# Modulation weights in slabs of whole k blocks with a detour through DRAM rows, a packed narrow block, norms in column halves, and low halves in four pieces

## The chip, the core and the metric

One core of a Trainium2 chip runs the whole program. The metric is the device time of one execution in microseconds (us). The core has a matrix engine (PE, TensorE), a vector engine (DVE), a scalar engine (ACT), a general engine (POOL, GpSimd) and a queue engine (SP, SyncE); ACT and SP issue transfers between DRAM and the on-chip memory SBUF, and the matrix engine writes into eight PSUM banks of 128x512 float32.

## What is computed

Two layers over 256 tokens of width 1024. Everything is float32. In each layer six rows of 1024 numbers, the *modulation*, are made from the conditioning vector c; they shift, scale and gate.

```python
c_act = jax.nn.silu(c)
for layer in range(2):
    mod = c_act @ w_ada[layer] + b_ada[layer]          # (1, 6 * 1024)
    sh1, sc1, gt1, sh2, sc2, gt2 = split(mod, 6)
    h = rms(x, g_mix[layer]) * (1 + sc1) + sh1
    x = x + gt1 * token_mixers(h, w_in, ..., w_br, w_mg, w_o)
    h = rms(x, g_ffn[layer]) * (1 + sc2) + sh2
    f = swiglu(h, w1_d, w3_d, w2_d) if layer == 0 else moe(h, w_router, w1_e, w3_e, w2_e)
    x = x + gt2 * f
return rms(x, g_final)
```

`token_mixers` projects h with `w_in` (1024 x 5152), runs three linear-attention branches (A: gated DeltaNet, whose triangular solve is done in six *levels* of doubling blocks; B: mLSTM; C: GLA), normalises and gates each branch, and merges them: `merged = sum over g of sigmoid(h @ w_mg[g] + b_mg[g]) * (branch[g] @ w_br[g])`, then `merged @ w_o`. `moe` is a top-2 choice out of eight experts.

## The kernel before

All weights stream from DRAM in *slabs* of 1 MB (128 partitions x 4 x 512 float32). `Schedule` and `schedule()` write down one list of slabs and one list of *jobs* (one use of one PSUM bank), and all engines walk these lists in order. SP loads slab n into slot n % 4 of the `ring` (L520), after the slab that stood there four places earlier was released.

A weight slab is used as two parts, so that the product keeps float32 precision: ACT copies it to the rounded *high half* (L1177, `wsplit<-ring`), POOL subtracts to get the *low half* (L623, one `tensor_tensor` over 128x2048), and PE multiplies high x high, low x high and high x low: 24 matmuls of 512 columns for a slab, 16 with the high half, 8 with the low half. `wsplit` has three slots. PE waits for each half on its own. A weight slab's ring slot is released by its low half. In the expert stage the low halves are DVE's work (L2129).

The modulation slabs ("ada") are not split. `mod_products` multiplies them as they lie in the ring: for one piece (0 to 5) and one half hf of its columns there are two slabs, each with four k blocks of 512 columns; block kk goes to rows 32 kk to 32 kk + 31 of a bank, so a bank ends with four partial sums. `take_part` (DVE, L1600) copies the bank to `late`, `mod_rows` (PE) multiplies it with the constant matrix `sum32` to add the four row groups and spread the sum over all partitions, and `add_mod` (DVE) adds it to a row of `b_ada` that was loaded in advance. A `mod_rows` waits for the `take_part` on DVE. An ada slab's slot is released by PE.

Where the modulation stands in the order of a layer:
- pieces 0 and 1 (shift and scale of the mixer) ahead of everything, then `gain` (L1584: `(1 + scale) * g_mix`), `normalise` (L1590 and L1580, whole rows of 1024 columns of each of the two token tiles), four transposes into `hT`, the narrow product of `wsm` (L671, `bank<-hT,wsm`, 32 outputs from eight k blocks) and then the first slab of `w_in`;
- pieces 3 and 4, half by half, in solve levels 1 to 4, behind the `X` product of token tile 1 and ahead of the second slab of the `w_in` group that runs beside that level;
- pieces 2 and 5 (the two gates) between the group `zC` and the first `mg` group, where SP's list also holds their eight slabs ahead of the first `w_mg` slab.

The root mean square: ACT squares four 128x512 pieces with a running sum (L1207), adds two sums per tile (L1210), takes Ln and then Exp of -0.5 times it (L1198, L1199, each with a table load of its own), and DVE waits for that. `small_loads` (L1216) issues 19 transfers on ACT's queue at the head of each layer: whole rows, the convolution taps (turned by PE into `cols`), and the narrow columns of `w_in` and of the router straight from the big matrices, in runs of 8 or 16 numbers. DVE's first use of anything waits for `small_landed` of all 19. At the head of layer 1 ACT waits for x before it issues them.

## Time and profile before

| what | us |
|---|---|
| median of 3 runs (lowest, highest) | 2178.07 (2173.68, 2181.68) |
| the profiled execution: its own time | 2175.69 |
| the profiled execution: span of its instructions | 2173.9 |
| PE busy | 1957.3 (90%) |
| POOL busy | 565.1 (26%) |
| expert stage, 1176 to 2140 us | 964 |

Read it by stage, since the shares of the whole mix a stage that PE fills (the experts) with stages in which engines wait for each other. Layer 0 runs to about 678 us (head to 67, projections to 159, levels to 246, scan to 301, entry of the merge to 336, merge to 441, w_o and second norm to 488, dense FFN to 678), layer 1's mixer to about 1109, routing to 1176, then experts. The chain of work that ended last is 79% PE, 10% DVE, and has some 30 us on ACT's queue, all in two places.

### The profile page before, as it was taken

What the parts mean: (1) busy time and instruction counts of PE and PEld (TensorE: products, weight loads), DVE (VectorE), ACT (ScalarE), POOL (GpSimd) and SP (SyncE); (2) the same over time, 40 slices, a digit from 0 to 9 for tenths busy, and PEclk for the clock granted to TensorE, in tenths of its full rate; (3) what the DMA queues carried; (4) which work ended last, traced back from release to release, by engine and by line L of the source; (5) the groups of instructions that cost most, each with busy time, mean ns of one, the idle gap of its engine ahead of it and who ended that gap; (6) DMA issues with size and microseconds to landing.
All of it is one profiled execution on the core that took longest, in us unless ns stands there. A gap on an engine that the chain in (4) does not pass through costs nothing.

```text
span 2173.9 us, 25372 instructions
## 1 busy us (share of the span) xinstructions
PE 1957.3 (90%) x10023; PEld 1598.1 (74%) x10023; DVE 1394.8 (64%) x1304; ACT 1140.8 (52%) x991; POOL 565.1 (26%) x200
## 2 busy tenths in 40 slices
PE   3899879969996699988987999999999999999993
PEld 0788767848884598775865888888888888888882
DVE  1567572550001466764446888888888888888884
ACT  2352214434431353314426777777777777777773
POOL 4345208847872353405850000000000000000000
PEclk8899989989998799999997999999999999999997
DMA  8335427534547434508635999999999999999991
GB/s 278 113 131 183 147 98 280 191 110 157 192 156 245 126 130 142 207 20 291 202 126 196 372 373 371 362 381 372 376 350 365 382 366 372 361 383 372 378 365 69
DMA packets 153046, 548.37 MB, mean 252 GB/s; under 512 B 18588, under 2 KB 21448, under 8 KB 109912
## 3 DMA queue, kind: packets, MB, share of 16 engines
q1 hardware_dynamic: 137136, 527.47, 65.9%
q10 hardware_dynamic: 15208, 17.11, 2.5%
q0 software_dynamic: 576, 2.10, 0.3%
q8 instruction: 82, 1.34, 0.2%
q14 instruction: 44, 0.36, 0.0%
HBM read 541.39 MB, written 5.24 MB: 251 GB/s over the span
## 4 chain that ended last, share of the span: by engine, by line
PE 79%; DVE 10%; ACTq 3%; ACT 2%; issue 2%; DMA 2%; POOL 1%; DVEq 0%; POOLq 0%
PE bank L671 77%; DVE work L1580 4%; ACTq L1216 2%; PE bank L675 2%; POOL wsplit L623 1%; DVE work L1675 1%; DMA brt<-in_b_router_dram 1%; ACT wsplit L1177 1%; DVE work L1590 0%; DMA ring<-in_w_mg_dram 0%; DVE xs L1580 0%; DVE hT L1580 0%; DVE mod L1584 0%; DVE st L1952 0%; DVE work L1673 0%
## 5 line engine op out<-in xcount | busy, mean ns | idle before, releaser
L671 PE MATMUL bank<-wsplit,hT 128*128 128x512 f32 (+1 forms) x3648 | 847.9, 389 | 4.2 <-DVEq L1627 2.1
L671 PEld LDWEIGHTS bank<-wsplit,hT 128*128 128x128 f32 x3648 | 674.4, 188 | 148.6 <-issue 5.0
L623 POOL TENSOR_TENSOR wsplit<-ring,wsplit 128x2048 fp32r<-128x2048 f32 (+1 forms) x120 | 545.5, 4564 | 563.5 <-ACT wsplit L1177 563.4
L671 PE MATMUL bank<-wsplit,act 128*128 128x512 f32 x2088 | 496.3, 395 | 8.7 <-DVEq L1627 6.6
L2129 DVE TENSOR_TENSOR wsplit<-ring,wsplit 128x2048 fp32r<-128x2048 f32 x192 | 439.7, 2292 | 78.1 <-ACT wsplit L1481 77.8
L671 PEld LDWEIGHTS bank<-wsplit,act 128*128 128x128 f32 x2088 | 393.1, 189 | 98.3 <-DVEq L1627 7.4
L1481 ACT ACTIVATE wsplit<-ring 128x2048 fp32r<-128x2048 f32 x192 | 368.2, 1919 | 137.2 <-PE bank L671 137.0
L2129 DVE TENSOR_TENSOR wsplit<-work,wsplit 128x2048 fp32r<-128x2048 f32 x144 | 329.4, 2291 | 49.4 <-ACT wsplit L1481 49.4
L1177 ACT ACTIVATE wsplit<-ring 128x2048 fp32r<-128x2048 f32 (+1 forms) x120 | 223.5, 1871 | 256.2 <-PE bank L671 159.9
L1481 ACT ACTIVATE wsplit<-work 128x2048 fp32r<-128x2048 f32 x144 | 276.2, 1919 | 104.3 <-PE bank L671 104.3
L636 POOL DMA_INDIRECT work<-expert_rows,row_no x4 | 4.1, 1034 | 994.9 <-issue 994.9
L671 PE MATMUL bank<-work 128*128 128x128 f32 (+4 forms) x1184 | 145.3, 292 | 20.6 <-DVEq L1881 6.4
L1580 DVE TENSOR_TENSOR work<-bank,work 128x512 f32<-128x512 f32 x80 | 55.4, 692 | 165.3 <-PE bank L671 147.1
L671 PE MATMUL bank<-wsplit,xgT 128*128 128x512 f32 x672 | 160.3, 394 | 0.0
L671 PEld LDWEIGHTS bank<-work 128*128 128x128 f32 (+3 forms) x1184 | 131.4, 181 | 38.6 <-issue 12.4
L671 PEld LDWEIGHTS bank<-wsplit,xgT 128*128 128x128 f32 x672 | 125.3, 188 | 27.0
L671 PE MATMUL bank<-hT,wsplit 128*128 128x256 f32 x960 | 125.7, 295 | 4.3 <-issue 1.8
L671 PEld LDWEIGHTS bank<-hT,wsplit 128*128 128x128 f32 x960 | 123.0, 203 | 8.0 <-issue 6.4
L675 PE MATMUL bank<-ident,work 128*128 128x128 f32 (+2 forms) x530 | 81.8, 295 | 49.0 <-DVEq L1593 36.5
L675 PEld LDWEIGHTS bank<-ident,work 128*128 128x128 f32 (+2 forms) x530 | 69.1, 156 | 65.0 <-DVEq L1593 39.1
L1580 DVE TENSOR_TENSOR work<-work,bank 128x512 f32<-128x512 f32 (+2 forms) x72 | 46.8, 650 | 95.8 <-PE bank L671 89.5
L1580 DVE TENSOR_TENSOR act<-bank,act 128x512 fp32r<-128x512 f32 (+1 forms) x32 | 21.6, 675 | 126.3 <-ACT act L1441 107.3
(247 smaller groups left out, 1089.4 us busy)
## 6 DMA issues: line engine op xcount, KB each, us to landing
ring<-in_w_e_dram SPq DMA_DIRECT2D x192, 1024.0 KB, 6.8
work<-in_w_e_dram SPq DMA_DIRECT2D x144, 1024.0 KB, 6.8
ring<-in_w_ada_dram SPq DMA_DIRECT2D x48, 1024.0 KB, 7.3
ring<-in_w_in_dram SPq DMA_DIRECT2D x40, 1024.0 KB, 6.8
ring<-in_w_d_dram SPq DMA_DIRECT2D x30, 1024.0 KB, 5.1
ring<-in_w_mg_dram SPq DMA_DIRECT2D x24, 1024.0 KB, 5.2
ring<-in_w_br_dram SPq DMA_DIRECT2D x12, 1024.0 KB, 5.1
ring<-in_w_o_dram SPq DMA_DIRECT2D x8, 1024.0 KB, 5.1
```

The lines of the kernel that those rows point to most:

```text
L623: pool.tensor_tensor(w[:, 1], ring[:, n % RING, 0:kt, 0:width], w[:, 0].bitcast(F32), ALU.subtract) \
L636: pool.indirect_dma_start(out=rows_of[j][:, t, :], out_offset=None, in_=ydram[0:rows, :], in_offset=bass.IndirectOffsetOnAxis(ap=row_no[:, ...
L671: return pe.matmul(o, a, b, start=start, stop=stop, skip_group_check=True, **kw)
L675: return pe.transpose(o, a, ident[0:n, 0:n])
L1177: act.activation(wsplit[:, w % SPLITS, 0, 0:kt, 0:width], ring[:, n % RING, 0:kt, 0:width], ACT.Copy).then_inc(S("high_ready"), 1)
L1216: act.dma_start(dst, src).then_inc(S(name), 16)
L1481: act.activation(wslot(blk, i)[:, 0], mslot(g % MRING), ACT.Copy).then_inc(S("mhigh_ready"), 1)
L1580: return v.tensor_tensor(o, a, b, op)
L1675: apart(*[v.scalar_tensor_tensor(dst[j][:, s:SEQ], src[j][:, 0:SEQ - s], tap(j, 3 - s), dst[j][:, s:SEQ], ALU.mult, ALU.add) for j in rang ...
L2129: v.tensor_tensor(w[:, 1], mslot(g % MRING), w[:, 0].bitcast(F32), ALU.subtract) \
```

## The change

What it does:
- **Slabs of whole k blocks.** An ada slab is now one k block of 128 rows by 2048 columns, two pieces at once (a *group*: pieces 0 and 1, 2 and 3, 4 and 5). Column block i goes to rows 32 i of the bank, so no row sums are needed: `sum32`, `take_part`, `mod_rows` and `add_mod` go. Each bank sums two k blocks, and DVE adds four banks to an accumulator in `late` that starts as the bias. ACT then stores four rows of it to a DRAM tensor `mod_rows` and loads them back, spread over all partitions, where they are needed. The number of ada slabs stays at 24 a layer.
- **Where they stand.** Layer 0: group 0 at the head, groups 1 and 2 in levels 1 to 4, one bank (two slabs) at each token tile. Layer 1: all three groups in layer 0's dense FFN, one bank behind each w1 and each w3 group. Nothing is left between `zC` and the first `mg` group; the turned branches 0 and 1 (`yT`) now stand behind that first group.
- **Ring.** In the dense FFN two more slots are used (`EXTRA`, in `work`).
- **Narrow weights.** They, the taps and a bias come ready packed as one tensor of 128x386; `small_loads` has 10 transfers, and their high and low halves are made ahead of the norm. In layer 1 they are loaded during the FFN.
- **Norms.** Columns 0 to 511 of both tiles are normalised and turned first, then the others; PE starts on the first four k blocks when the first half is there. Ln and Exp are replaced by Sqrt on ACT and a reciprocal on DVE.
- **POOL's low halves** are made in four instructions of 128x512, with one semaphore step at the last.
- `ahead` on ACT stops at an ada slab once it has taken one weight slab.

```diff
-def mod_group(s, l, piece, hf):
-    s.group([("ada", l, k, piece * D + hf * W512) for k in range(2)], [("mod", l, piece, hf)])
...
+def mod_group(s, l, group, j, *where):
+
+    s.group([("ada", l, 2 * j + i, group) for i in range(2)], [where + ("mod", l, group, j)])
...
             for t in range(NT):
                 s.add(("X", l, lev, t))
+                if l == 0:
+                    mod_group(s, l, 1 + (lev - 1) // 2, 2 * ((lev - 1) % 2) + t)
                 if t == 0:
                     s.first(("in", l, 0, col))
...
-        mod_groups(s, l, (2, 5))
-        s.add(*[("yT", l, g, t) for g in range(2) for t in range(NT)])
         for g in range(3):
             for hf in range(2):
+                i = 2 * g + hf
                 s.group([("mg", l, g, k, hf) for k in range(2)], [("mg", l, g, hf, t) for t in range(NT)])
+                if i == 0:
+                    s.add(*[("yT", l, y, t) for y in range(2) for t in range(NT)])
...
                 if BEFORE[n] is not None:
                     sp.wait_ge(S(lows_by[BEFORE[n]][0]), lows_by[BEFORE[n]][1])
                 elif SLOT[n] >= RING:
                     sp.wait_ge(S("h_ready"), 4 * NT)
...
-                pool.tensor_tensor(w[:, 1], ring[:, n % RING, 0:kt, 0:width], w[:, 0].bitcast(F32), ALU.subtract) \
-                    .then_inc(S("low_pool"), 1)
+                for kk in range(kt):
+                    ins = pool.tensor_tensor(w[:, 1, kk], mslot(SLOT[n])[:, kk, 0:width], w[:, 0, kk].bitcast(F32), ALU.subtract)
+                ins.then_inc(S("low_pool"), 1)
...
+                    for i in range(4):
+                        ins = mm(o[32 * i:32 * i + 32, :], cactf[:, k:k + 1].broadcast_to([P, 32]),
+                                 mslot(SLOT[n])[:, i, :], si == 0, si == 1)
...
                 def make_hT(which):
+                    for q in range(2):
+                        for t in range(NT):
+                            pe.wait_ge(S("h_ready"), (2 * l + which) * 4 + 2 * q + t + 1)
                             transposes(("hT", l, which, t, q), lambda i: h[:, t, (4 * q + i) * P:(4 * q + i + 1) * P])
-                    pe.wait_ge(S("hT_ready"), (2 * l + which + 1) * 4)
+                    pe.wait_ge(S("hT_ready"), (2 * l + which) * 4 + 2)
+                    second_half[0] = (2 * l + which + 1) * 4
...
                         if f < len(widths):
                             up("w1", f)
+                            mod_products(l + 1, *divmod(2 * f, 4), "ffn")
                         if f > 0:
                             turn(f - 1)
                         if f < len(widths):
                             up("w3", f)
+                            mod_products(l + 1, *divmod(2 * f + 1, 4), "ffn")
...
+            def store_row(g):
+
+                act.wait_ge(S("mod_row_ready"), g + 1)
+                load(f"mods_stored{g}", mods[2 * g:2 * g + 2, :].rearrange("a (i n) -> (a i) n", n=W512),
+                     mod_acc(g)[0:P:32, :])
+                if g == 0:
+                    bias_row(2)
+
+            def row_loads(l):
+
+                for s in range(2):
+                    load("rows_landed", mod[:, s, :], mod_source(l, s).broadcast_to([P, D]))
...
                     g_low(len(widths) - 1)
+                    v.wait_ge(S("rows_landed"), 2 * 48)
+                    gain(grow[1])
+                    narrow_low(l + 1)
                     v.wait_ge(S("down_done"), 2 * len(widths))
```

Three places in the order of an engine. First ACT at the head of layer 0: the transfers that it issues behind the activation of c (`cactf`), before:

```order
L1216 DMA work<-in_g_mix_dram 128x1024
L1216 DMA mod<-in_b_ada_dram 128x1024 x2
L1216 DMA work<-in_conv_a_dram 4x1536
L1216 DMA work<-in_conv_b_dram 4x512
L1216 DMA bglar<-in_b_gla_dram 2x128
L1216 DMA wsm<-in_w_in_dram 128x8x8 x2
L1216 DMA wsm<-in_w_in_dram 128x8x16
L1216 DMA wsm<-in_w_router_dram 128x8x8
L1216 DMA wgla<-in_w_gla_dram 16x256
```

and what ACT does there now, once the small transfers are issued (`packed` holds the narrow weights, L1221 is the square, `late` the accumulator of the modulation):

```order
L1279 ACTIVATE wsm<-packed 128x320
L1221 ACTIVATE work,st<-xs 128x512
L1224 ACTIVATE st<-st,cst 128x1
L1221 ACTIVATE work,st<-xs 128x512 x2
L1224 ACTIVATE st<-st,cst 128x1
L1221 ACTIVATE work,st<-xs 128x512
L1227 ACT_TABLE_LOAD
L1227 ACTIVATE st<-st 128x1 x2
L1231 DMA mod_rows<-late 4x512
L1231 DMA late<-in_b_ada_dram 4x512
L1231 DMA mod<-mod_rows 128x1024 x2
L1192 ACTIVATE wsplit<-ring 128x2048 x2
```

The narrow weights left the list of many small runs, and a store and two loads of the modulation now stand between the norm's root and the first weight split.

Second, PE between `zC` and the merge of layer 0, before (the first row is `zC`, the `ident` row turns the branches, `act_49` is the turned branch):

```order
L671 MATMUL bank<-wsplit,hT 128x512 x48
L671 MATMUL bank<-ring,cactf 32x512 x16
L671 MATMUL bank<-late,sum 128x512
L671 MATMUL bank<-ring,cactf 32x512 x8
L671 MATMUL bank<-late,sum 128x512
L671 MATMUL bank<-ring,cactf 32x512 x8
L671 MATMUL bank<-late,sum 128x512 x2
L675 MATMUL bank<-ident,work 128x128 x16
L671 MATMUL bank<-wsplit,hT 128x512 x48
L671 MATMUL bank<-wsplit,act_49 128x512 x24
```

and now:

```order
L700 MATMUL bank<-work 128x128 x4
L700 MATMUL bank<-wsplit,hT 128x512 x96
L704 MATMUL bank<-ident,work 128x128 x16
L700 MATMUL bank<-wsplit,act_49 128x512 x24
L700 MATMUL bank<-wsplit,hT 128x512 x48
```

`zC` and the first `mg` group now follow each other, and the turns come behind both.

Third, PE in the dense FFN of layer 0, before:

```order
L671 MATMUL bank<-wsplit,hT 128x512 x144
L675 MATMUL bank<-ident,work 128x128 x8
L671 MATMUL bank<-wsplit,hT 128x512 x48
L671 MATMUL bank<-wsplit,act_49 128x512 x48
L671 MATMUL bank<-wsplit,hT 128x512 x48
```

and now:

```order
L700 MATMUL bank<-wsplit,hT 128x512 x48
L700 MATMUL bank<-ring,cactf 32x512 x8
L700 MATMUL bank<-wsplit,hT 128x512 x48
L700 MATMUL bank<-ring,cactf 32x512 x8
L700 MATMUL bank<-wsplit,hT 128x512 x48
L700 MATMUL bank<-work,cactf 32x512 x8
L704 MATMUL bank<-ident,work 128x128 x8
```

Eight matmuls with `cactf` (two ada slabs) stand behind every 48 of w1 or w3.

## Rows read from the trace of the kernel before

**Rows 1.** The page's costliest groups: count | busy us, mean ns | idle before.
```profile
L623 POOL TENSOR_TENSOR wsplit<-ring,wsplit 128x2048 fp32r<-128x2048 f32 (+1 forms) x120 | 545.5, 4564 | 563.5 <-ACT wsplit L1177 563.4
```

**Rows 2.** The same group with its shapes kept apart.
```profile
L623 POOL TENSOR_TENSOR wsplit<-ring,wsplit 128x1024 fp32r<-128x1024 f32 x6 | 14.4, 2401 | 6.6 <-ACT wsplit L1177 6.6
```

**Rows 3.** By stretch: length, PE, PEld, DVE, ACT, POOL busy, clock, DMA, GB/s.
```profile
159.00:246.00 87.00, 85.39 (x545) 70.39 (x546) 60.18 (x76) 26.65 (x26) 41.79 (x9) 0.97 0.55 194
...
488.00:678.00 190.00, 188.02 (x883) 157.05 (x884) 15.59 (x25) 72.40 (x59) 143.34 (x34) 0.99 0.52 172
...
1176.00:2140.00 964.00, 961.53 (x4352) 790.44 (x4352) 830.56 (x459) 715.19 (x510) 0.00 (x0) 1.00 0.95 362
```

**Rows 4.** Timeline, head of layer 0: start, us, engine, operation [idle before].
```profile
28.52 1.06 PE L671 MATMUL bank<-ring,cactf 128*32 128x512 f32 x8 [1.08 <-DMA ring<-in_w_ada_dram]
...
44.01 0.69 DVE L1600 COPY late<-bank 128x512 f32<-128x512 f32 x1 [20.84 <-DMA brt<-in_b_router_dram]
...
46.95 9.00 POOL L623 TENSOR_TENSOR wsplit<-ring,wsplit 128x2048 fp32r<-128x2048 f32 x2 [26.78 <-ACT wsplit L1177]
...
52.35 4.68 DVE L1584 SCALAR_TENSOR_TENSOR mod<-mod,work 128x1024 f32<-128x1024 f32 x1 [0.15 <-DVE mod L1580]
...
67.15 5.14 PE L671 MATMUL bank<-hT,wsm 128*32 128x256 f32 x24 [2.76 <-DVEq L1627]
```

**Rows 5.** Timeline, from the end of the dense FFN to layer 1's first projection.
```profile
678.34 3.64 PE L671 MATMUL bank<-ring,cactf 128*32 128x512 f32 x32
...
683.97 0.69 DVE L1580 TENSOR_TENSOR xs<-xs,work 128x512 f32<-128x512 f32 x1
...
737.36 4.60 PE L671 MATMUL bank<-hT,wsm 128*32 128x256 f32 x24 [2.75 <-DVEq L1627]
```

**Rows 6.** Timeline, solve level 3 of layer 0.
```profile
200.63 1.02 PE L671 MATMUL bank<-late,sum 128*128 128x512 f32 x2
...
204.94 9.59 POOL L623 TENSOR_TENSOR wsplit<-ring,wsplit 128x2048 fp32r<-128x2048 f32 x2 [9.12 <-ACT wsplit L1177]
205.09 9.98 DVE L1580 TENSOR_TENSOR work<-work 128x512 f32<-128x512 f32 x2 [0.22 <-DVE work L1580]
...
210.65 1.92 PE L671 MATMUL bank<-ring,cactf 128*32 128x512 f32 x16
...
219.63 2.05 PE L671 MATMUL bank<-work 128*128 128x128 f32 x16 [1.39 <-DVEq L1807]
```

**Rows 7.** Timeline, from `zC` to the merge of layer 0.
```profile
300.78 11.18 PE L671 MATMUL bank<-wsplit,hT 128*128 128x512 f32 x48
...
312.11 3.74 DVE L1580 TENSOR_TENSOR work<-work,st 128x1024 f32<-128x1024 f32 x3 [0.68 <-ACT st L1199]
...
323.51 0.69 DVE L1600 COPY late<-bank 128x512 f32<-128x512 f32 x1 [0.22 <-DVE work L1580]
...
333.24 1.91 ACT L1177 ACTIVATE wsplit<-ring 128x2048 fp32r<-128x2048 f32 x1 [18.54 <-DMA ring<-in_w_mg_dram]
...
347.29 4.97 PE L671 MATMUL bank<-wsplit,act 128*128 128x512 f32 x21
```

**Rows 8.** Timeline, end of the merge and second norm of layer 0.
```profile
435.65 3.50 DVE L1580 TENSOR_TENSOR work<-work 128x512 f32<-128x512 f32 x1
...
475.77 1.28 ACT L1198 ACT_TABLE_LOAD   x1
...
478.92 1.28 DVE L1590 SCALAR_TENSOR_TENSOR work<-xs,st,mod 128x1024 f32<-128x1024 f32 x1 [4.79 <-ACT st L1199]
...
488.31 34.54 PE L671 MATMUL bank<-wsplit,hT 128*128 128x512 f32 x144 [2.06 <-DVEq L1627]
```

**Rows 9.** The page's DMA issues: KB each, median us from issue to landing.
```profile
ring<-in_w_in_dram SPq DMA_DIRECT2D x40, 1024.0 KB, 6.8
...
mod<-in_b_ada_dram ACTq DMA_DIRECT2D x8, 512.0 KB, 4.6
...
out_dram<-xs SPq DMA_DIRECT2D x2, 512.0 KB, 2.7
```

More of the change, by code:

```diff
@@ L31 @@
 RING = 4
+EXTRA = 2
 SPLITS = 3
@@ L181, in schedule, with place_slabs @@
     return s
+def place_slabs(slabs):
+    dense = [n for n, (key, _, _) in enumerate(slabs) if key[0] in ("w1", "w2", "w3")]
+    wide = range(dense[0], dense[-1] + 1)
+    free = list(range(RING))
+    extras = list(range(RING, RING + EXTRA))
+    slot, uses, before, last = [], [], [], {}
+    for n in range(len(slabs)):
+        if n == wide.start + RING:
+            free = extras + free
+        if n == wide.stop:
+            free = [i for i in free if i < RING]
+        i = free.pop(0)
+        free.append(i)
+        slot.append(i)
+        before.append(last.get(i))
+        uses.append(sum(1 for j in slot if j == i))
+        last[i] = n
+    return slot, uses, before
 def place_jobs(jobs):
@@ L311, in hybrid_kernel @@
         LATE_AT = nc.sbuf_base - 4 * 4 * D
-        part = late[:, 0:2 * W512].rearrange("p (i n) -> p i n", i=2)
         WORK = 18442
@@ L740, in feature_group, with mod_products @@
                 group(keys, 2, by_features())
-            parts = [0]
-            def mod_products(l, piece, hf):
-                o = begin(("mod", l, piece, hf))
+            def mod_products(l, group, j, *where):
+                o = begin(where + ("mod", l, group, j))
                 for si in range(2):
```

341 lines of the change are left out of this document (176 added, 165 removed).

## The prediction, made blind

> **What bounds the kernel now.** I read the busy time by stretch first. In the expert stage PE is busy 961.5 of 964 us [rows 3]; nothing of the change reaches into it, so the change acts on the other 1210 us. There PE is full in the solve levels (85.4 of 87) and in the dense FFN (188.0 of 190) [rows 3]: whatever is added to PE there costs its full price. Then the timeline at the places where PE waits. At the head of layer 0 the last modulation slab that PE waits for came at about 28.5 us, but DVE stood idle for 20.8 us until the last small transfer landed at 44 us [rows 4]; the narrow product began at 67.15. At the head of layer 1 x is complete at 684.7 (683.97 plus 0.69) and the narrow product begins at 737.36 [rows 5]: 52.7 us of nearly serial work. Between zC and the merge PE ends at 312 us (300.78 plus 11.18), and ACT waited 18.5 us for the first w_mg slab, which stood behind eight modulation slabs; the first branch product began at 347.29 [rows 7].
>
> One more reader's point: POOL and DVE exclude each other. While POOL ran two low halves from 204.94 to 214.53, two DVE operations of 128x512 took 9.98 us together [rows 6], where such an operation takes 0.69 [rows 5]. `gain` took 4.68 us against POOL's 9.00 [rows 4].
>
> **Prices.** An ada slab costs PE 0.91 us (3.64 for four) [rows 5], a row sum 1.02 [rows 6], of which about 0.87 is its own step. A weight slab is 5.76 us of PE (34.54 over six) [rows 8]. POOL's low half is 4.56 us for 2048 columns [rows 1] and 2.40 for 1024 [rows 2]: 2.16 for 1024 more, 0.25 fixed. Four pieces of 512 are 4.6 us if only the first pays the fixed part, 5.3 if each does; I take 4.9, in the middle, as no row shows POOL's large instructions without a wait between them.
>
> **The parts.**
>
> 1. *Dense FFN.* 24 ada slabs of layer 1 come in: 24 x 0.91 = **+22**. Nothing hides it, PE is full. Slabs become ten per 36.6 us (six weight slabs at 5.5 and four at 0.91); the expert stage moves 362 GB/s [rows 3], that is a slab in 2.9 us, so 29 us for ten: DMA stays under PE. DVE's four additions per pass are 2.8 us on an engine that is busy 15.6 of 190 us [rows 3].
>
> 2. *Head of layer 1.* Only the norm and the turn remain. But DVE now makes `gain` and the narrow low half ahead of the residual, and the latter waits for ACT, which first splits two w_in slabs (the second when the first last w2 slab is done) and then loads a table: residual about 2 us later. Both w_in slabs' low halves then run on POOL beside four residual additions, up to 1.2 us of waiting each: 3 us. So x is complete at about 689.6. Then four squares and two small ones 3.6, table 1.28 [rows 8], roots 0.5, reciprocal 0.2, three half-norms of two operations 4.4, two lows 1.5, the last half-norm 1.5, its turn 0.5, gaps included: 13.9, narrow product at 703.5 where it was 737.36: **-34**. (The FFN's 22 us are counted above.)
>
> 3. *Head of layer 0.* Eight ada slabs, x and now 0.9 MB of small transfers instead of 2 MB move until about 30.5 us; PE 1.9, DVE 0.9, so the sum stands at 33.5. Then the store and two loads through DRAM: a store's landing is 2.7 us, a spread row's 4.6 [rows 9], with four w_in slabs in the queues beside it; I take 3 and 8, 44.5. Narrow low half and `gain` 2.7 with POOL's two low halves running again, then 8.1 for the half-norms and some 1.5 of waits for POOL: narrow product at about 56, where it was 67.15: **-11** (-5 to -17).
>
> 4. *Entry of the merge, twice.* PE begins w_mg when ACT has split it, 0.5 us after zC's end at 312. What is late next is the branches' gating on DVE, 11.4 us (312.11 to 323.51) [rows 7], all of it SBUF work, and now two low halves of POOL (eight pieces of 1.2) run at the same time. If they alternate, the first low half is there at 321, the second at 329, and DVE ends at 331; PE ends the first mg group at 331, turns 1.9, waits 1 to 2 for the first two lows of yT, and starts the branch product at 333.7 instead of 347.29: -13.6. Layer 1 has the same rows 668 us later. Both: **-27** (-16 to -36, the latter without the collision).
>
> 5. *Levels.* Layer 1 loses two ada slabs and a row sum per level, 4 x (1.82 + 0.87) = 10.8, and a stall of 0.8 at level 3, which DVE's waits for POOL make; I take **-11**, as DVE is then nearer to the bound in the first level. Layer 0 has four ada slabs a level and no row sum: 4 x (1.82 - 0.87) = +4; its stall of 1.39 [rows 6] goes. But in the ring of four a w_in slab is now issued only when PE has consumed the ada pair of the half level before. A half level is 9.85 us. From that pair's end to the slab's landing 6.3 us (6.8 is the median [rows 9]), 1.9 ACT, 4.9 POOL: the low half comes 13.1 to 14 us after it, and PE wants it 9.85 + 3.75 = 13.6 after it. With DVE in between it will be late by about 0.5 us in most of eight halves: +4. Layer 0's levels: **+6.6** (+2 to +16).
>
> 6. *Second norms, twice.* From the last square (0.63 us of small sums ahead of the table load at 475.77) to PE's slab at 488.31 it was 13.2 [rows 8]; with one table load instead of two and the half norms it is 10.1: -3 each, **-6**. *End of the merge:* a DVE operation that took 3.50 [rows 8] will wait for one piece at most: -2.3 each, **-4.5**. *Final norm:* **-1**. *Projections:* PE waits there for three or four low halves after ACT, each 0.3 later: **+2** for both layers.
>
> **Sum.** 22 - 34 - 11 - 27 - 11 + 6.6 - 6 - 4.5 - 1 + 2 = -63.9. Against the profiled execution's own time: 2175.7 - 63.9 = 2111.8. That execution lies 2.4 below the median of the runs, 2178.1: **2114**.
>
> Two rules weighed, in sentences that the sum does without. The store and the loads in part 3 took 11 us by my reading of the rows. The Trainium skill (DMA: Bandwidth & Descriptors, Anatomy of one DMA) gives, for transfers that GpSimd issues, about 2.0 us fixed, mostly the receipt of the last byte, plus bytes over 436 GB/s; by that the store is 2.0, the two rows 4.4, and the total would be 4.6 us lower; no row here shows a store of 8 KB. The second is on the pieces: the Trainium skill (GPSIMD Engine Reference, Instruction dispatch) has a core begin its next instruction as soon as its share of the last is done, which speaks against a gap in which DVE could get in; the time that it gives is rival B's.
>
> **Rivals.**
> - *A. The ring stalls more, the entries collide more.* Layer 0's levels +16 instead of +6.6, the entries -8 each instead of -13.5: 2114 + 9.4 + 11 = **2134**. For it: PE's need and the arrival in part 5 differ by half a microsecond. Against it: DMA is busy only 0.55 there [rows 3].
> - *B. The pieces hold the port as one.* Then no DVE operation gets in before the fourth piece. Merge ends (4.5), the stalls in the levels (2), some 3 us at each head, and 2 at each entry stay: +16, **2130**. For it: no semaphore stands between the pieces. Against it: between two whole low halves DVE did get in (its 9.98 us are two waits) [rows 6].
> - *C. DMA or the banks hold PE in the dense FFN*, at each of twelve ada pairs by 2 to 3 us: +30, **2144**. Against it: six slots, and 29 against 36.6 us.
> - *D. Slower than before: a piece is dear.* If a piece of 512 takes 1.6 us or more (semaphores, port switching against DVE), POOL needs 6.4 us for a slab where PE needs 5.76, and becomes the bound in 44 slabs of the two merges and w_o and 30 of the FFN (where it has 6.1): at 1.6 it costs 28 + 9, at 1.85 (7.4 a slab) 72 + 39 = 111 less the gains: **2225** in the end; the change turns to a loss from about 1.7. Against it: 1.2 to 1.33 by rows 1 and 2.
> - *E. It does not do what it says:* the head of layer 1 keeps waiting, since the small transfers or the DRAM rows come late during the FFN: +15, 2129. Against it: they are issued two passes ahead.
>
> **Chances.** The forecast 0.55 (its own terms give 2095 to 2126), A 0.20, B 0.10, C 0.06, E 0.04, D 0.03, and 0.02 for a gain beyond 2095. To hold 8 in 10 the range must reach A and B: **2093 to 2142**. A measurement of this kernel can tell about 0.5% (11 us) from no change; every case but D ends below 2167: faster 0.95, same 0.02, slower 0.03.
>
> **What would show it.** The FFN's stretch from its first slab to x complete grows by 22 (against C's 50). The narrow product of layer 1 comes 19 us after x is complete less the residual's delay; ada matmuls are gone from 301 to 347 us, and the first branch product follows zC's end by about 22 us. The gaps before the low-half matmuls in layer 0's levels tell A from the forecast; the mean of POOL's pieces tells D; the longest DVE operation on SBUF operands (near 1.9 us against 4 to 5) tells B. I would be wrong if a wait that I don't see, on ACT's queue above all (it now waits for stores and rows in order, ahead of its weight splits), takes the place of the ones removed.

## The result, and the profile after

The changed kernel takes **2117.89 us** (median of 4 runs, 2114.12 to 2119.46) against 2179.88 (2173.68 to 2182.19) of the kernel before beside it: ratio **0.973**, 95% interval 0.9708 to 0.9753. Its profiled execution took 2114.12 us, with a span of 2112.4. The page's lines on busy time and clock:

```profile
PE 1922.4 (91%) x9941; PEld 1579.4 (75%) x9941; DVE 1341.0 (63%) x1301; ACT 1136.3 (54%) x987; POOL 644.8 (31%) x556
...
PEclk9999999989999799989989999999999999999997
...
PE 80%; DVE 8%; ACT 3%; DMA 3%; POOL 2%; issue 2%; ACTq 0%; DVEq 0%; POOLq 0%
```

POOL now runs 80 us longer in many small pieces. A whole program is best compared by its landmarks. This table takes the start of PE's groups from the two timelines and sets the difference of each stage beside the terms of the prediction:

| stage | before | after | difference | predicted |
|---|---|---|---|---|
| start to narrow product, layer 0 | 67.15 | 63.46 | -3.7 | -11 |
| to the end of the last w_in slab beside the levels | 172.3 | 178.2 | +5.8 | +7.6 |
| scan, to zC | 61.3 | 59.4 | -1.9 | none |
| zC to first branch product | 46.5 | 33.8 | -12.7 | -13.6 |
| merge and second norm, to the FFN | 141.0 | 135.9 | -5.1 | -5.2 |
| FFN and head of layer 1, to its narrow product | 249.1 | 237.8 | -11.2 | -12 |
| to the last w_in slab, layer 1 | 170.3 | 158.9 | -11.4 | -10 |
| scan, layer 1 | 60.7 | 61.9 | +1.1 | none |
| zC to first branch product, layer 1 | 47.1 | 33.4 | -13.7 | -13.6 |
| merge and norm, to the router | 140.1 | 135.6 | -4.6 | -5.2 |
| router to the end | 1018.3 | 1014.2 | -4.1 | -1 |

The sum is -61.5 against -63.9. All but the first row are within about 3 us of their terms, and the first one is where I was wrong. Of the -4.1 in the last row nothing is the experts' (963.7 us before, 963.6 after): 2.0 lie in the routing, whose products ran at a granted clock of 0.74 instead of 0.62, and 2.1 behind the last product.

**The head of layer 0.** Timeline of the kernel after (start, duration, engine, line, operation; in brackets the idle time before it and what ended it), against [rows 4]:

```profile
32.48 0.20 ACT L1277 ACTIVATE cf<-cf 128x4 f32<-128x4 f32 x1 [17.63 <-DMA brt<-in_b_router_dram]
...
36.85 0.54 ACTq L1231 DMA_DIRECT2D mod_rows<-late  x1
40.86 0.50 ACTq L1231 DMA_DIRECT2D late<-in_b_ada_dram  x1
41.40 0.93 ACTq L1231 DMA_DIRECT2D mod<-mod_rows  x2
...
44.38 12.40 POOL L645 TENSOR_TENSOR wsplit<-ring,wsplit 128x512 fp32r<-128x512 f32 x8 [23.44 <-ACT wsplit L1192]
...
46.93 1.51 DVE L1630 TENSOR_TENSOR wsm<-packed,wsm 128x320 fp32r<-128x320 f32 x1 [15.18 <-DMA mod<-mod_rows]
...
52.34 1.63 DVE L1630 TENSOR_TENSOR work<-work,mod 128x512 f32<-128x512 f32 x1
```

The sum was complete at 31.74, sooner than my 33.5. But the store is in ACT's queue behind the small tables, which wait for the last of ten small transfers (issued at 11.13, landed at 32.45), and behind the norm's squares. So it left at 36.85. The rows were there at 46.9, and from then to the narrow product it took 16.5 us more: POOL's eight pieces (44.38 to 56.78) ran beside DVE's next six operations, which took 10.0 us together. The same six take 4.6 undisturbed (0.49, 1.23, two of 0.75, two of 0.69).

**The entry of the merge**, against [rows 7]:

```profile
300.98 11.17 PE L700 MATMUL bank<-wsplit,hT 128*128 128x512 f32 x48
...
312.01 5.70 DVE L1630 TENSOR_TENSOR work<-work,st 128x1024 f32<-128x1024 f32 x3
312.55 27.08 POOL L645 TENSOR_TENSOR wsplit<-ring,wsplit 128x512 fp32r<-128x512 f32 x16 [63.60 <-ACT wsplit L1192]
...
321.09 9.87 PE L700 MATMUL bank<-wsplit,hT 128*128 128x512 f32 x32 [4.61 <-POOL wsplit L645]
...
334.74 5.78 PE L700 MATMUL bank<-wsplit,act 128*128 128x512 f32 x24 [2.03 <-DVEq L1689]
```

The 18.5 us in which ACT waited for w_mg are gone. POOL's pieces and DVE's gating take turns, the three multiplications 5.70 instead of 3.74.

**The levels of layer 0**, PE's timeline, the only four waits for a slab's split between 160 and 248 us:

```profile
184.79 2.11 PE L700 MATMUL bank<-wsplit,hT 128*128 128x512 f32 x8 [1.02 <-POOL wsplit L645]
...
202.00 3.87 PE L700 MATMUL bank<-wsplit,hT 128*128 128x512 f32 x16 [0.37 <-ACT wsplit L1192]
207.88 2.13 PE L700 MATMUL bank<-wsplit,hT 128*128 128x512 f32 x8 [2.01 <-POOL wsplit L645]
...
229.26 2.13 PE L700 MATMUL bank<-wsplit,hT 128*128 128x512 f32 x8 [0.67 <-POOL wsplit L645]
```

Together 4.07 us, where I had put +4, though in four places and not eight.

**FFN and head of layer 1**: the windows view of the FFN (stretch, us, busy time and count of PE, PEld, DVE, ACT, POOL, granted clock, DMA share, GB/s) and four rows of the timeline:

```profile
471.00:685.00 214.00, 212.12 (x1076) 160.49 (x1075) 25.65 (x38) 79.18 (x63) 161.76 (x136) 1.00 0.78 290
```
```profile
679.03 5.77 PE L700 MATMUL bank<-wsplit,act 128*128 128x512 f32 x24 [1.68 <-DVEq L1689]
...
687.42 1.04 DVE L1630 TENSOR_TENSOR xs<-xs,work 128x512 f32<-128x512 f32 x1
...
692.67 0.69 DVE L1630 TENSOR_TENSOR xs<-xs,work 128x512 f32<-128x512 f32 x1
...
708.46 4.56 PE L700 MATMUL bank<-hT,wsm 128*32 128x256 f32 x24
```

PE stays full over 214 us instead of 190 [rows 3], +24. x is complete at 693.36, 8.6 us behind the FFN's last product, and the narrow product follows 15.1 us later; I had 13.9. It was 52.7 in [rows 5].

### The profile page after: what moved, and what is told of

Read it like the earlier page. It is cut to its first block, busy times and chain, and to the rows that moved or that the text cites. A ratio compares the mean times of both kernels' runs of the same rounds, so it can differ in the third digit from the quotient of the medians.

```text
span 2112.4 us, 25508 instructions
## 1 busy us (share of the span) xinstructions
PE 1922.4 (91%) x9941; PEld 1579.4 (75%) x9941; DVE 1341.0 (63%) x1301; ACT 1136.3 (54%) x987; POOL 644.8 (31%) x556
## 4 chain that ended last, share of the span: by engine, by line
PE 80%; DVE 8%; ACT 3%; DMA 3%; POOL 2%; issue 2%; ACTq 0%; DVEq 0%; POOLq 0%
PE bank L700 78%; DVE work L1630 3%; PE bank L704 2%; POOL wsplit L645 2%; DMA ring<-in_w_in_dram 1%; DMA brt<-in_b_router_dram 1%; DVE work L1727 1%; ACT wsplit L1192 1%; DVE work L1653 1%; DVE xs L1630 0%; ACT work L1221 0%; DVE st L1999 0%; DVE act L1630 0%; ACTq L1231 0%; DVE work L1725 0%
## 5 line engine op out<-in xcount | busy, mean ns | idle before, releaser
L700 PE MATMUL bank<-wsplit,hT 128*128 128x512 f32 (+1 forms) x3648 | 853.6, 391 | 16.5 <-POOL wsplit L645 14.3
L645 POOL TENSOR_TENSOR wsplit<-ring,wsplit 128x512 fp32r<-128x512 f32 (+1 forms) x424 | 563.7, 1366 | 397.3 <-ACT wsplit L1192 397.3
L700 PEld LDWEIGHTS bank<-wsplit,act 128*128 128x128 f32 x2088 | 392.5, 189 | 108.0 <-DVEq L1689 13.7
L2180 DVE TENSOR_TENSOR wsplit<-work,wsplit 128x2048 fp32r<-128x2048 f32 x144 | 329.5, 2291 | 49.2 <-ACT wsplit L1531 49.2
L1192 ACT ACTIVATE wsplit<-ring 128x2048 fp32r<-128x2048 f32 (+1 forms) x106 | 199.4, 1894 | 244.0 <-PE bank L700 130.9
L1630 DVE TENSOR_TENSOR work<-bank,work 128x512 f32<-128x512 f32 x72 | 49.8, 692 | 179.7 <-PE bank L700 162.2
L704 PEld LDWEIGHTS bank<-ident,work 128*128 128x128 f32 (+2 forms) x498 | 62.6, 151 | 99.9 <-DVEq L1656 77.2
L1630 DVE TENSOR_TENSOR late<-late,bank 128x512 f32<-128x512 f32 x24 | 16.5, 688 | 149.3 <-PE bank L700 148.2
```

Of the source, the lines that this page charges most:

```text
L645: ins = pool.tensor_tensor(w[:, 1, kk], mslot(SLOT[n])[:, kk, 0:width], w[:, 0, kk].bitcast(F32), ALU.subtract)
L700: return pe.matmul(o, a, b, start=start, stop=stop, skip_group_check=True, **kw)
L704: return pe.transpose(o, a, ident[0:n, 0:n])
L1192: act.activation(wsplit[:, w % SPLITS, 0, 0:kt, 0:width], mslot(SLOT[n])[:, 0:kt, 0:width], ACT.Copy).then_inc(S("high_ready"), 1)
L1630: return v.tensor_tensor(o, a, b, op)
L2180: v.tensor_tensor(w[:, 1], mslot(g % MRING), w[:, 0].bitcast(F32), ALU.subtract) \
```

## The experiments

Each ratio is against the kernel before run beside it. The medians of the kernel before lie between 2173.04 and 2179.88 us from one such set to the next, so microseconds of different sets differ by up to 7 for that alone: compare the ratios, with the 0.973 of the changed kernel. Stage lengths are from the profiled executions, one for each kernel.

**1. POOL's low half in one instruction again.**

```diff
-                for kk in range(kt):
-                    ins = pool.tensor_tensor(w[:, 1, kk], mslot(SLOT[n])[:, kk, 0:width], w[:, 0, kk].bitcast(F32), ALU.subtract)
+                ins = pool.tensor_tensor(w[:, 1], mslot(SLOT[n])[:, 0:kt, 0:width], w[:, 0].bitcast(F32), ALU.subtract)
```

> The changed kernel with POOL's low half in one instruction again. Theory 1 (POOL and DVE exclude each other instruction by instruction, so pieces let DVE in): DVE operations on SBUF operands beside a low half take up to 4.6 us again where they now take 1.4 to 1.6; the merge's last operation 3.5 again (+2.3 each layer), the residual at the head of layer 1 about 3 later, the norm at the head of layer 0 about 2 later, against it 0.5 us less for each low half that PE waits for (some 10 of them, -5): 2117.9 becomes 2119 to 2127. Theory 2 (the pieces buy nothing; they only make POOL's 4.56 us into 5.04): the time is lower, 2110 to 2115.

Measured 2142.70, ratio 0.9851 (0.9832 to 0.987): 25 us slower than with pieces (26 by the ratios), nearly three times the most that I gave it. Theory 2 falls and theory 1 has the direction, not the size. Timeline of the one-piece kernel at the entry:

```profile
308.35 12.32 DVE L1629 TENSOR_TENSOR work<-work,st 128x1024 f32<-128x1024 f32 x3
308.90 21.59 POOL L644 TENSOR_TENSOR wsplit<-ring,wsplit 128x2048 fp32r<-128x2048 f32 x4 [63.95 <-ACT wsplit L1191]
...
331.15 3.68 PE L703 MATMUL bank<-ident,work 128*128 128x128 f32 x16 [9.39 <-DVEq L2013]
...
338.97 7.64 PE L699 MATMUL bank<-wsplit,act 128*128 128x512 f32 x24 [4.14 <-DVEq L1688]
```

The three multiplications take 12.32 us where pieces let them have 5.70. zC to branch product is 41.6 and 41.3 us instead of 33.8 and 33.4: 16 of the 25. The rest is in the merges (+5.2 and +2.9), the FFN with layer 1's head (+2.7) and layer 1's projections and levels (+6.5). Against it layer 0's projections and levels are 4.7 shorter without pieces. PE waits there for whole low halves, and four pieces take longer (5.04 us undisturbed, against 4.57 for the one instruction): the waits for a split in the levels are 1.15 us (0.61 and 0.54) instead of 4.07.

**2. The kernel before, with pieces alone.** The same edit the other way.

> The kernel before with nothing changed but POOL's low half in four pieces. Theory 1 (pieces help by themselves): merge ends -4.5, stalls in the levels -2, gain and the norm at both heads -3 to -5, pieces on PE's path +3 to +5: 2172 to 2177 against 2179.9. Theory 2 (the pieces pay only where low halves and DVE's serial work were brought together by the rest of the change): within 2 us of before.

Measured 2174.00 over 10 runs, ratio 0.9998 (0.9983 to 1.0013). That is theory 2's number, but its reason is only half shown. The merges are 2.5 and 1.6 us shorter, close to the 2.3 each that I had, layer 0's projections and levels 3.4 and its entry 1.1; the heads and layer 1's entry do not move. Together this is 8.6 us of gain, and layer 0's scan, where nothing was edited, takes 7.1 us more (68.4 instead of 61.3). Its last 104 products, before and in this kernel:

```profile
289.66 11.36 PE L671 MATMUL bank<-work 128*64 128x128 f32 x104 [0.22 <-DVEq L1913]
```
```profile
285.92 18.80 PE L672 MATMUL bank<-work 128*64 128x128 f32 x104 [1.53 <-DVEq L1914]
```

They ran at a granted clock of 0.54 (284 to 296 us) instead of 0.88. So pieces alone are worth nothing in the total, which is some 8 us in four stages less what the clock took back in a fifth; why it did so is not shown. The 16 us at the entries are absent here: only once the modulation slabs had left the entry did low halves and gating meet.

One more thing in this trace bears on rival B. In the merge of layer 0 one DVE operation of 128x512, 0.69 us alone, took 13.87, and its twin in layer 1 took 13.93 (at 1055.19):

```profile
386.19 16.29 POOL L624 TENSOR_TENSOR wsplit<-ring,wsplit 128x512 fp32r<-128x512 f32 x13
389.16 13.87 DVE L1581 TENSOR_TENSOR work<-work 128x512 f32<-128x512 f32 x1
```

It ended at 403.03, half a microsecond after the last of eleven pieces that POOL ran one behind the other. Here DVE did not get in between two pieces at all. PE ran on without a gap, so it cost nothing.

**3. The kernel before, without the eight slabs in the entry.** This variant leaves their products and row sums out, so its gates hold the bias alone.

```diff
-        mod_groups(s, l, (2, 5))
...
-                mod_pieces(l, (2, 5))
...
-                ahead(("mod", l, 5, 1))
+                ahead(("zC", l, 1))
...
-                add_mods(l, ((2, gates[2]), (5, gates[5])))
```

> The kernel before without the eight modulation slabs and four row sums per layer between zC and the merge (left out with their additions, so the two gates hold the bias alone). Theory 1 (these slabs held the ring, and the first w_mg slab landed late for that alone): the first branch product follows zC by about 34 us instead of 46.5, in both layers, 24 to 28 us in all: 2152 to 2156. Theory 2 (moving them frees less, because DVE's gating would be late without them too, once POOL's whole low halves run beside it): under 20 us.

Measured 2164.02, ratio 0.9947 (0.9927 to 0.9968): only 11 us, and the entries are 39.1 us both, -7.4 and -8.0. Theory 2. Its timeline shows who is late next:

```profile
312.05 7.92 DVE L1578 TENSOR_TENSOR work<-work,st 128x1024 f32<-128x1024 f32 x3 [0.67 <-ACT st L1197]
313.82 10.50 POOL L622 TENSOR_TENSOR wsplit<-ring,wsplit 128x2048 fp32r<-128x2048 f32 x2 [71.40 <-ACT wsplit L1175]
...
320.00 5.40 DVE L1578 TENSOR_TENSOR late<-late,normr 128x1024 f32<-128x1024 f32 x1
...
329.47 11.16 PE L670 MATMUL bank<-wsplit,hT 128*128 128x512 f32 x48
```

DVE waits for whole low halves, and PE, in the old order, has the turns ahead of the w_mg group, so it begins w_mg only at 329.5. The 13 us of each entry are thus some 7.5 for the slabs and some 5.5 for the new order (w_mg ahead of the turns) together with the pieces; no run has the new order without the rest.

**4. No modulation slabs in the FFN.** The 24 slabs of layer 1 are left out, and layer 1 runs on bias rows.

```diff
-                    mod_group(s, l + 1, *divmod(2 * f, 4), "ffn")
...
-                            mod_products(l + 1, *divmod(2 * f, 4), "ffn")
```

> The changed kernel without the 24 modulation slabs of layer 1 in the dense FFN (their matmuls, transfers and additions are left out; layer 1 then runs on the bias rows alone). Theory 1 (PE is full there and pays 0.91 to 1.0 us for each): 22 to 24 us less, 2094 to 2096, and the FFN's stretch is 190 again. Theory 2 (transfers or banks cost more than the products): over 26 us less.

Measured 2087.53, ratio 0.9603 (0.9585 to 0.9622). FFN and head of layer 1 take 213.3 us instead of 237.8: **24.5** for 24 slabs, 1.02 each where I had 0.91. That is theory 1, half a microsecond above its range: PE pays for the products and for little else. A pair takes 1.92 in the profile of after, and the windows show PE busy for 212.12 of 214 us. The total is below theory 1's 2094 to 2096, as a further 3.7 us lie in layer 1's levels and scan (-2.1 and -1.6), where nothing was edited.

**5. No modulation slabs in layer 0's levels.** The 16 slabs of groups 1 and 2 are left out, with their additions.

```diff
-                if l == 0:
-                    mod_group(s, l, 1 + (lev - 1) // 2, 2 * ((lev - 1) % 2) + t)
...
-                        if l == 0:
-                            mod_products(l, 1 + (lev - 1) // 2, 2 * ((lev - 1) % 2) + t)
```

> The changed kernel without the 16 modulation slabs of groups 1 and 2 in the solve levels of layer 0 (their products, transfers and additions are left out; the gates and the second norm of layer 0 then run on the bias alone). Theory 1 (PE pays 0.9 us for each and the ring of four stalls by 4 us in all): the stretch from the first projection to the last one beside the levels, 172.7 us, falls by 17 to 20 us. Theory 2 (the stalls are DVE's and POOL's, not the ring's): it falls by 14.5 and the gaps ahead of the low-half matmuls stay. The one-piece run has gaps of 0.61 and 0.54 there instead of 1.02, 2.01 and 0.67, which speaks for a share of POOL's longer pieces.

Measured 2091.25, ratio 0.9618 (0.9595 to 0.9641). The stretch from first projection to last slab is 150.6 us instead of 172.7, **-22.1**, and all four gaps are gone. It is more than the 17 to 20 of theory 1. A half level without pair and gap begins 8.15 us after the one ahead of it, with a pair 10.19, so a pair costs 2.04, as in the FFN: 16.3 for eight. The gaps with what follows them cost some 5 more, and 0.7 stay without a place. In the kernel after, each of ACT's splits between 160 and 242 us ended an idle time of 0.7 to 14.6 us when its slab landed; here none of them waits for a landing. So the gaps come from the ring, and POOL's longer pieces add to them (1.15 us with whole low halves, experiment 1). The kernel after pays 22 us here, where that of before paid for 8 slabs and 4 row sums.

**6. The pairs ahead of the scores.**

```diff
                 for t in range(NT):
-                s.add(("X", l, lev, t))
                 if l == 0:
                     mod_group(s, l, 1 + (lev - 1) // 2, 2 * ((lev - 1) % 2) + t)
+                s.add(("X", l, lev, t))
```

> The changed kernel with the modulation pair of each half level of layer 0 ahead of the score matmuls instead of behind them. Theory 1 (the ring of four holds the w_in slab until PE has consumed the pair of the half before; each second half is late by 0.7 to 2.0 us): the slabs are issued a score group (0.95 us of PE plus its wait, some 1 to 2 us) earlier, the gaps before the low-half matmuls go, layer 0's levels shrink by 2 to 4 us: 2114 to 2116. Theory 2 (the gaps are ACT's and POOL's work, not the slab's arrival): the gaps stay within 0.3 us, no change. Rival 3: the pair now delays the score matmuls that DVE waits for, and the levels grow by up to 4.

Measured 2118.62, ratio 0.9735 (0.9716 to 0.9753): no change in the total. The gaps shrink from 4.07 to 1.81 us (0.31 and 1.50), as theory 1 said, and yet the stretch is 174.1 us instead of 172.7. The scores, for which DVE waits, come a pair later: theory 1 on the cause, rival 3 on the result.

**7. ACT's order at the head of layer 0.**

```diff
-                    small_tables(l)
                     act.wait_ge(S("x_landed"), 16)
...
                     store_row(0)
+                    small_tables(0)
                     row_loads(0)
```

> The changed kernel with ACT's work at the head of layer 0 in another order (squares and roots, then the store of the modulation row, then the small tables, then the two row loads) and DVE's narrow low half ahead of its wait for the rows. Theory 1 (the small transfer that lands last, at 32.45 us, holds the store behind ACT's table and norm work): the store is issued at 31.9 instead of 36.85, the rows are there at 42 instead of 46.9, layer 0's narrow product begins 6 to 8 us earlier, at 55.5 to 57.5, and the time falls by as much: 2110 to 2112. Theory 2 (the store and the rows are bound by the DMA queues behind the w_in slabs, which SP issues from 23 us on): the rows land no earlier than 45.5, gain under 2 us.

Measured 2111.79, ratio 0.9712 (0.9692 to 0.9732). The narrow product begins at 60.40, 3.1 us earlier, not 6 to 8. Timeline:

```profile
32.00 0.54 ACTq L1231 DMA_DIRECT2D mod_rows<-late  x1
37.06 0.50 ACTq L1231 DMA_DIRECT2D late<-in_b_ada_dram  x1
...
39.14 0.34 ACTq L1231 DMA_DIRECT2D mod<-mod_rows  x1
```

The store leaves at 32.00, as expected, and gives 4.9 us. Then it takes 5.06 us instead of 4.01 until ACT goes on behind its landing, beside the w_in slabs, and the next bias row, queued right behind it, waits for that landing ahead of the small tables. These run from 37.60 and hold the row loads until 39.14, so the rows are used from 44.72 instead of 46.93. ACT's queue is what held them; my new order had mostly moved the wait. And behind the rows DVE still met POOL's pieces: another 15.7 us to the narrow product. In the total the gain is 4 us by the ratios, which their intervals do not separate from nothing.

**8. w_mg's first slabs split early.**

```diff
+                first_mg = [key for key, _, _ in plan.slabs].index(("mg", l, 0, 0, 0))
+                slabs_ahead(first_mg + 1)
                 for s in range(2):
                     load("ffn_rows_landed", mod[:, s, :], mod_source(l, 3 + s).broadcast_to([P, D]))
...
+                slabs_ahead(first_mg + 2)
                 act.wait_ge(S("oss_ready"), l + 1)
```

> The changed kernel in which ACT splits the first w_mg slab during the scan (POOL makes its low half there, where it is idle for 63.6 us) and the second one behind the branches' squares. Theory 1 (at the entry of the merge, POOL's two low halves and DVE's gating, 11.4 us alone, now hold each other up): PE goes from zC to w_mg without its wait of 4.6 us, DVE's gating ends at about 326 instead of 332, the first branch product begins at 328 to 330 instead of 334.74, in both layers: -9 to -13, 2105 to 2109. Theory 2 (the gating alone sets the branch product, POOL costs it nothing): PE's first mg group ends earlier but the branch product begins at 333 or later, gain under 3 us. Against both: the low half made during the scan may hold DVE's scan steps by 1 to 3 us.

Measured 2120.78, ratio 0.9747 (0.9729 to 0.9765). No gain, as in theory 2, but not for its reason: PE's wait for POOL is gone, yet ACT went on to split later slabs, so POOL was at work all through the gating again, and the gating ended at 332.8, not at 326. The branch product begins 34.5 us after zC instead of 33.8, and the merge behind it is 2.5 and 2.7 us longer. Timeline of this kernel:

```profile
309.14 23.07 POOL L645 TENSOR_TENSOR wsplit<-ring,wsplit 128x512 fp32r<-128x512 f32 x12 [38.41 <-ACT wsplit L1192]
...
327.36 2.06 DVE L1633 TENSOR_TENSOR late<-late,normr 128x1024 f32<-128x1024 f32 x1
...
332.98 0.69 DVE L1633 TENSOR_TENSOR act<-bank,act 128x512 fp32r<-128x512 f32 x1 [0.22 <-DVE work L1633]
...
335.24 7.76 PE L700 MATMUL bank<-wsplit,act 128*128 128x512 f32 x24 [6.80 <-DVEq L1692]
```

The turned branches stood ready at 328.4, but DVE gated the third branch first. And PE's idle time has moved. The windows view (stretch, us, PE's busy time and count, granted clock, DMA share, GB/s), first after, then this kernel:

```profile
316.00:320.00 4.00, 0.49 (x3) 0.90 0.00 0
320.00:324.00 4.00, 2.91 (x7) 0.50 0.36 118
324.00:328.00 4.00, 4.00 (x15) 0.74 0.41 153
328.00:332.00 4.00, 4.00 (x25) 1.00 0.96 312
```
```profile
328.00:332.00 4.00, 0.44 (x3) 0.50 1.03 368
332.00:336.00 4.00, 0.77 (x2) 0.50 1.01 364
336.00:340.00 4.00, 4.00 (x12) 0.57 0.51 199
340.00:344.00 4.00, 4.00 (x19) 1.00 0.03 6
```

In both, PE idles for some microseconds, the granted clock goes to 0.50 (1.2 GHz), and it comes back a few microseconds after PE is busy again. PE pays for this in the products that follow: 12 or 15 matmuls in 4 us instead of 19. In the kernel after, the slow products are those of the w_mg group, while DVE was still gating (until 332.3), so little hung on them; here they are those of the branch, on the path.

**9. The turned branches' low halves ahead of the third gating.**

```diff
                 for g, (o, z) in enumerate(((oA, zA), (nB, oBg), (oC, zC))):
+                    if g == 2:
+                        y_low(0)
+                        y_low(1)
...
-                y_low(0)
-                y_low(1)
```

> The changed kernel with one move on DVE: the low halves of the two turned branches come ahead of the third branch's gating. In the run with early w_mg slabs the turned branches stood ready at 328.4 us while DVE gated the third branch until 332.8 (6.7 us beside POOL), and the branch product began at 335.24. Theory 1 (DVE's order sets the branch product once w_mg is early, but here PE ends the first w_mg group at 330.8 anyway): here it moves by 0 to 1.5 us per layer, total -3 to +1. Theory 2 (DVE's order sets it here too): -3 per layer or more.

Measured 2121.41, ratio 0.9754 (0.973 to 0.9778), no change that the intervals show: the branch product comes 0.7 and 0.4 us sooner, as expected, but the merges are 4.3 and 4.2 longer, which I had not. DVE gates the third branch from 337.21 on, and its first sum of the merge, which frees a bank for PE, starts at 341.38 where it was 336.86. PE idles then, and the clock follows (windows of this kernel, as above):

```profile
340.00:344.00 4.00, 1.43 (x7) 0.99 0.86 305
344.00:348.00 4.00, 4.00 (x12) 0.58 0.12 44
```

**10. Both moves**, the edits of 8 and 9 together.

> Both moves: w_mg's first slabs split early, and the turned branches' low halves ahead of the third gating. Theory 1 (only together do they bring the branch product forward, since PE's wait for POOL and DVE's order are late one behind the other): it begins 29 to 31 us after zC's start instead of 33.8, and PE's idle time ahead of it is under 3 us instead of 6.8, so that the granted clock is back at 1.00 when it starts; 2105 to 2110. Theory 2 (the gating of the first two branches beside POOL sets it): 33 us or more, 2116 to 2121.

Measured 2114.90, ratio 0.9726 (0.9701 to 0.9752). The branch product begins 30.1 us after zC in both layers, 3.7 and 3.3 sooner, as theory 1 said. But PE still waits four times ahead of it (0.77, 1.02, 0.66 and 2.35 us), and the product then takes 8.23 us instead of 5.78:

```profile
332.14 8.23 PE L700 MATMUL bank<-wsplit,act 128*128 128x512 f32 x24 [2.35 <-DVEq L1692]
```

The merges are 3 us longer, 2.4 of them in this product in layer 0, and 7.0 us of gain at the two entries become nothing that this measurement can tell.

**11. Three of the moves at once** (7, 8 and 6).

> The changed kernel with the new order at the head, the early w_mg slabs and the modulation pairs ahead of the scores together. If the three act in different places, as theory 1 of each says, their gains add: 2117.9 less 6 to 8, 9 to 13 and 2 to 4 is 2093 to 2101. If one of them fell alone, the sum is that of the others.

Measured 2118.64, ratio 0.9746 (0.9729 to 0.9762). The narrow product is at 60.03, 3.4 us sooner, and the entries and merges give it all back. This was planned with 6 to 8, before their own results were in; they do not add to what I said.

**12. The best version**: both moves at the entry, and the head in a better order.

```diff
                     store_row(0)
+                    small_tables(0)
+                    slabs_ahead(plan.need[("hT", 0, 0, 0, 0)] + 1)
                     row_loads(0)
+                    bias_row(2)
```

> Both moves at the merge's entry, and the head of layer 0 with the store first, then the small tables and the first w_in split while it lands, then the row loads, and the next bias row behind them. At the head the rows are issued at 37 instead of 39.1 and POOL's low halves start 4 us earlier beside fewer of DVE's: narrow product at 56 to 58 instead of 60.4. If that adds to the entries' gain by theory 1: 2099 to 2106; if the entries gain nothing: 2111 to 2115.

Measured **2106.88**, ratio **0.9689** (0.9667 to 0.971), better than both kernels (9 us below the changed one by the ratios). It lies a microsecond above what I gave for gains that add, but most of it is one gain: the narrow product begins at 56.16, 7.3 us before that of the changed kernel, and up to the router only 1.8 more come in. Timeline:

```profile
34.62 1.89 ACT L1192 ACTIVATE wsplit<-ring 128x2048 fp32r<-128x2048 f32 x1
...
36.60 11.24 POOL L645 TENSOR_TENSOR wsplit<-ring,wsplit 128x512 fp32r<-128x512 f32 x8 [15.66 <-ACT wsplit L1192]
36.89 0.82 ACTq L1231 DMA_DIRECT2D mod<-mod_rows  x2
...
48.54 0.75 DVE L1656 SCALAR_TENSOR_TENSOR work<-xs,st,mod 128x512 f32<-128x512 f32 x1
...
56.16 3.95 PE L700 MATMUL bank<-hT,wsm 128*32 128x256 f32 x24
```

The tables and the first split now lie inside the store's landing, the rows leave as it lands, and POOL is done at 47.8, so behind the rows only `gain` and the two operations of the first norm half meet it. The rows are used 3.2 us earlier than in the kernel after (43.75), and from there to the narrow product it takes 12.4 us instead of 16.5, the narrow low half being made ahead of them: both waits, for ACT's queue and for POOL, had to go.

## Why the prediction was right or wrong, point by point

The total was met within 4 us, but partly by luck: the head of layer 0 gave 7.3 us less than its term, and the other stages together 4.9 more than theirs, 3.1 of these behind the router and 0.8 in the scans, where I had no reason for them.

1. *Dense FFN*, +22: measured +24 by the landmarks and 24.5 by experiment 4. No stall on DMA or banks, so rival C (+30 more) did not come. The term was mis-sized by 0.1 us a slab.
2. *Head of layer 1*, -34: the narrow product stood 52.7 us behind a complete x and stands 15.1 behind it. x itself is delayed by 2.3 (8.6 against 6.3 behind the FFN). That is -35.3. The residual's waits for POOL were 0.35 and 0.11 us, not the 3 that I took, and the rest took 15.1 where I had 13.9, so two errors cancel in part. Rival E (it keeps waiting) did not come.
3. *Head of layer 0*, **-11: this step failed**; it was -3.7, outside my -5 to -17. The working had the sum at 33.5, the rows at 44.5 and the narrow product at 56 (its own terms add to 56.8). They came at 31.7, 46.9 and 63.5. Two terms were wrong.
   - *The way to the rows, 2.4 late.* What I left out is named in my own last sentence, but not priced: ACT's queue. The store waited 5.1 us behind small tables whose last transfer took 21.3 us from issue to landing, and behind the squares. The earlier sum and the shorter row loads hid half of it: the store took 4.0 (I had 3), the rows 5.5 from the first one's issue to the second's landing (I had 8). By the Trainium skill's rule (DMA: Bandwidth & Descriptors, Anatomy of one DMA, stated for transfers that GpSimd issues) I had estimated 2.0 and 4.4. Here, on ACT's queue and beside the w_in slabs, the store took twice that, and the measurement decides.
   - *From the rows on, 5.0 more.* DVE's six operations beside POOL's pieces lost 5.4 us; my terms hold some 2.5 for that (1.5 of waits, and 1.0 in the 2.7 for the narrow low half and `gain`).
   
   Experiment 7 gave the store back its time, found a second wait in the same queue, and left DVE beside POOL's pieces (42.01 to 54.61): 60.40. With both waits reduced (experiment 12, which changes ACT's order and POOL's start at once) the narrow product begins at 56.16.
4. *Entries*, -27: measured -26.4, and in the way described, with the first low half at 321, the second group's end at 331 and PE's wait for the lows of yT at 2.0. This was the best step, and its hinge was the pieces: with POOL's low halves whole (experiment 1) it would have been -11.
5. *Levels*: layer 1 -11.4 with its projections against -10; layer 0 +5.8 with its projections against +7.6. The ring's stall, +4, was 4.07, and its cause was the ring (experiment 5) with a share of POOL's longer pieces (experiment 1). I had eight short waits and it was four, one of them 2.01, so the sum fits better than the working. Rival A (levels +16, entries -8 each) did not come.
6. *Norms and merge ends*, -5.2 a layer: -5.1 and -4.6 (norms -2.8 and -1.9, merges -2.4 and -2.7).
7. *Price of a piece*: 1.26 us undisturbed, 5.04 for four, against the 4.9 that I took; 1.37 on average over the page's group, DVE's turns included. Rival D's dear piece (1.6 or more) did not come.

Rival B, that no DVE operation gets in before the fourth piece, did not come in the changed kernel: beside POOL's pieces DVE's 128x512 operations on SBUF operands took 1.43 to 1.71 us, and never the 4 to 5 of a whole low half. But it is not refuted as a mechanism: with the same pieces in the kernel before, two such operations waited through eleven pieces each (experiment 2). The Trainium skill has a GpSimd core begin its next instruction when its share of the last is done (GPSIMD Engine Reference, Instruction dispatch), which I took to speak against a gap. The 13.87 us agree with that, the 1.43 to 1.71 do not, and what decides between the two is open.

That rival was also priced wrongly. I gave it +16, from four places, and the run of whole low halves is +25 (experiment 1). What I missed is that it would hit the entries with 8 us each, not 2, since DVE's gating there is six large operations in a row.

The scans moved by -1.9 and +1.1 with nothing edited in them. In layer 0 the windows show the clock at 1.00 in the kernel after where it was 0.84 and 0.88 before (272 to 296 us), and 56 equal products took 5.38 us where they had taken 7.97. In layer 1 the first two groups of 56 took 16.89 us at a clock of 0.63 (893 to 911 us), before 13.89 at 0.82 (934 to 950 us). So this is the clock's part, and it differs from one kernel to the next.

## What to carry to other kernels

Before you price a transfer that is new on the path, read the in-order queue that issues it: everything ahead of it there, each wait for a landing above all, is part of its time. Two engines that exclude each other are worth cutting into small pieces where serial work of one meets long instructions of the other, and not everywhere: here the same edit gave 25 us behind the rest of the change and nothing in the total by itself, where it helped some stages and one unedited stage ran slower. When you count what such a collision costs, count every operation that will run beside the other engine, at the price that it has there (0.7 us became 1.4 to 1.7). And moving an idle stretch of PE is not removing it: in these runs the products that followed one of 4.6 to 6.8 us ran at a lower clock, so let it stand ahead of work that is not on the path.

## What the runs showed of the hardware that I had not expected

- How soon short idle stretches of PE reach its clock. With a wait of 4.6 us in the kernel after, the granted clock was 0.50 in the window from 320 to 324, and with four short waits in experiment 10 the branch product behind them took 8.23 us instead of 5.78.
- POOL's 128x512 pieces are 1.26 us each undisturbed, and DVE's operations of 0.69 to 0.75 take 1.43 to 1.71 between them: as a rule they take turns. Twice, in the kernel of experiment 2, they did not, and one operation of DVE waited 13.87 and 13.93 us through eleven pieces.
- A transfer of 4 KB, the last of ten on ACT's queue, took 21.3 us while all queues together moved some 390 GB/s; 64 KB on the same queue took about as long. What cost the time was the place in the queue, not the size.
